# Sums of squares from GpSimd to VectorE, and the last norm of two token groups applied by token after the transposes

## The edit

From norm 3 on, ScalarE writes the first square of a norm into the norm's PSUM bank, and VectorE adds the other seven to it there (the last addition writes `acc`); GpSimd adds only for norms 0 to 2. For groups 1 and 2, norm 7 is no longer applied on the transposed layout: GpSimd multiplies the FFN output by its per-feature coefficient in place, the sum over partitions gives one number per token (token on the partition), TensorE transposes the residual and the multiplied output into two PSUM banks, ScalarE copies one with the token's factor as scale, and VectorE adds the other. Six banks hold three such pieces; the SP queue loads the residual. The estimates and due times change (`STRETCH`, `SLACK`), and the transposes of group 0 are planned before the product `TURNED_BY`, the first of the last step but one in the list.

```diff
+TURNED_BY = (len(STEPS) - 2, 0, 0)
+SUMS_ON_DVE = 3
...
+def on_pool(g, n):
+    return n < SUMS_ON_DVE
+
+
+def by_token(g, n):
+    return g > 0 and n == 7
...
+            op("PE", "main", key, cost, *los, *free, ("clo", STEPS[s][0], i, COMBO_PARTS - 1) if first else None,
+               ("turned", 0, N_TURNS - 1) if (s, j, i) == TURNED_BY else None)
...
     def norm(chain, g, n, squares):
         before, held = ACC_BEFORE[g, n], BANK_BEFORE[g, n]
         for m in range(1, KT):
-            op("POOL", (chain, g), ("acc", g, n, m), pool_time(GT), squares[0], squares[m],
-               ("inv", *before, INVERSES - 1) if before and m == 1 else None)
-        op("PE", (chain, g), ("sum", g, n), 0.7, ("acc", g, n, KT - 1), ("used", *held) if held else None,
+            if on_pool(g, n):
+                op("POOL", (chain, g), ("acc", g, n, m), pool_time(GT), squares[0], squares[m],
+                   ("inv", *before, INVERSES - 1) if before and m == 1 else None)
+            else:
+                op("DVE", ("accs", g), ("acc", g, n, m), dve_time(GT, True), squares[0], squares[m],
+                   ("inv", *before, INVERSES - 1) if before and m == KT - 1 else None)
+        op("PE", (chain, g), ("sum", g, n), 0.35 if by_token(g, n) else 0.7, ("acc", g, n, KT - 1), ("used", *held) if held else None,
            ("mtake", MODS_BEFORE_TURN[g, n]) if (g, n) in MODS_BEFORE_TURN else None,
            ("turned", 0, N_TURNS - 1) if (g, n) == (1, 7) else None)
+        if by_token(g, n):
+            op("DVE", (chain, g), ("inv", g, n, INVERSES - 1), 0.5, ("sum", g, n))
+            op("ACT", (chain, g), ("root", g, n), ROOT - 0.4, ("inv", g, n, INVERSES - 1))
+            return
         op("ACT", (chain, g), ("root", g, n), ROOT, ("sum", g, n))
         for i in range(INVERSES):
-            op("DVE", (chain, g), ("inv", g, n, i), 0.65, ("root", g, n))
+            op("DVE", (chain, g), ("inv", g, n, i), 0.73, ("root", g, n))

     def squares(chain, g, n, after):
+        held = None if on_pool(g, n) else BANK_BEFORE[g, n]
         for m in range(KT):
-            op("ACT", (chain, g), ("sq", g, n, m), act_time(GT), *after(m))
+            op("ACT", (chain, g), ("sq", g, n, m), act_time(GT), *after(m), ("used", *held) if held and m == 0 else None,
+               ("mtake", MODS_BEFORE_TURN[g, n]) if m == 0 and (g, n) in MODS_BEFORE_TURN else None,
+               ("turned", 0, N_TURNS - 1) if m == 0 and (g, n) == (1, 7) else None)
         return [("sq", g, n, m) for m in range(KT)]

...
+STRETCH = {"junction": 2.0, "first": 1.4, "combo": 2.0, "tsum": 1.4, "mods": 2.5, "last": 5.6, "accs": 1.7,
+           ("last", 0): 6.0, ("turned", 0): 20.0}
+SLACK = {"sum": -1.0, "add": -0.5, "gsum": -1.5, "copy": 2.5, "fresh": 2.0, "take": 0.5}
...
+            for g in (NG - 1, 1):
+                sp.wait_ge(done, DONE["P", STEP_OF[1, 1][-1], HB - 1, A22])
+                sp.wait_ge(x_stored[g], 16 * 4)
+                t0, t1 = norm_cols(g, 7)
+                sp.dma_start(over_hi[g][:, :, 0:t1 - t0], scratch_x[:, :, t0:t1]).then_inc(x_loaded[g], 16)
...
+                if n and not by_token(g, n):
                     pe.matmul(spread_of(g, n), ones[:, :], acc[:, g % 2, 0:t], start=True, stop=True
...
-                    b = T_BANK if g == 0 else i
-                    pe.wait_ge(x_new[g], KT * 3 + 4 * (i // 3 + 1))
+                    b, c0 = T_BANK, i % 3 * P
                     if g == 0:
                         if i:
                             pe.wait_ge(t_freed[0], i)
                     else:
                         pe.wait_ge(added, len(ADDED_NO))
-                        if g == 1:
-                            pe.wait_ge((t_freed_dve if i % 2 else t_freed)[NG - 1], i // 2 + 1)
+                        pe.wait_ge(x_loaded[g], 16 * 4)
+                        if piece_before(g, i):
+                            v, x = piece_before(g, i)
+                            pe.wait_ge(t_freed_dve[v], x + 1)
+                        b = piece_bank(g, i)
+                        for c in range(4):
+                            pe.transpose(bank[b + 1][:, c * P:(c + 1) * P], over_hi[g][:, 4 * (i // 3) + c, c0:c0 + P], ident)
+                    pe.wait_ge(x_new[g], KT * 3 + 4 * (i // 3 + 1))
                     for c in range(4):
                         last = pe.transpose(bank[b][:, c * P:(c + 1) * P], ycols(g, 7, 4 * (i // 3) + c, t0, t0 + P), ident)
                     last.then_inc(t_ready[g], 1)
...
+                out = norm_squares_of(g, n)[:, m, 0:t1 - t0]
+                if m == 0 and not on_pool(g, n):
+                    out = spread_of(g, n)
+                    if BANK_BEFORE[g, n]:
+                        act.wait_ge(*norm_used(*BANK_BEFORE[g, n]))
+                    if (g, n) in MODS_BEFORE_TURN:
+                        act.wait_ge(mod_taken, MOD_TAKE_NO[MODS_BEFORE_TURN[g, n]])
+                    if (g, n) == (1, 7):
+                        act.wait_ge(t_freed[0], N_TURNS)
+                act.activation(out, ycols(g, n, m, t0, t1), ACT.Square).then_inc(squares[g], 1)
...
-                for i in range(0, N_TURNS, 1 if g == 0 else 2):
+                for i in range(N_TURNS):
                     yield
                     act.wait_ge(t_ready[g], i + 1)
                     if g:
+                        act.wait_ge(rstd_ready[g], 8)
                         dst = last_stage[:, (NG - 1 - g) * N_TURNS + i, :]
-                        act.activation(dst, bank[i][:, :], ACT.Copy).then_inc(t_freed[g], 1)
+                        act.activation(dst, bank[piece_bank(g, i)][:, :], ACT.Copy, scale=var[:, g, i % 3:i % 3 + 1]
+                                       ).then_inc(t_freed[g], 1)
...
+                if by_token(g, 7):
+                    yield
+                    norm_begin(g)
+                    return
                 yield from norm_inverse(g)
                 yield from post_norm(g, 1, 3)

             def turned(g):
-                for i in range(1, N_TURNS, 2):
+                for i in range(N_TURNS):
                     yield
                     dve.wait_ge(t_ready[g], i + 1)
-                    dve.tensor_copy(last_stage[:, (NG - 1 - g) * N_TURNS + i, :], bank[i][:, :]).then_inc(t_freed_dve[g], 1)
+                    dve.wait_ge(t_freed[g], i + 1)
+                    x = last_stage[:, (NG - 1 - g) * N_TURNS + i, :]
+                    dve.tensor_tensor(x, x, bank[piece_bank(g, i) + 1][:, :], ALU.add).then_inc(t_freed_dve[g], 1)
+
+            def norm_accs(g):
+                for n in range(SUMS_ON_DVE, 8):
+                    t, done_at = width(g, n), None
+                    for m in range(1, KT):
+                        yield
+                        dve.wait_ge(squares[g], KT * n + m + 1)
+                        if done_at is not None:
+                            dve.wait_ge(dve_step, done_at)
+                        total, last = spread_of(g, n), m == KT - 1
+                        before = ACC_BEFORE[g, n]
+                        if last and before:
+                            dve.wait_ge(var_ready[before[0]], before[1] + 1)
+                        ins = dve.tensor_tensor(acc[:, g % 2, 0:t] if last else total, total, norm_squares_of(g, n)[:, m, 0:t], ALU.add)
+                        if last:
+                            ins.then_inc(acc_ready[g], 1)
+                        else:
+                            done_at = mark(ins)
...
+            def gains(g):
+                for m in range(KT):
+                    yield
+                    pool.wait_ge(mod_taken, MOD_TAKE_NO[COEFS_FROM[7]])
+                    pool.wait_ge(squares[g], KT * 7 + m + 1)
+                    x = ycols(g, 7, m, *norm_cols(g, 7))
+                    pool.tensor_scalar(x, x, coef[:, 1, 3, m, LAT_C:LAT_C + 1], None, ALU.mult).then_inc(x_new[g], 1)
```

More of the change, by code:

```diff
@@ L541, in work @@
             first = s == STEP_OF[STEPS[s][0], 1][0] and j == 0
-            op("PE", "main", key, cost, *los, *free, ("clo", STEPS[s][0], i, COMBO_PARTS - 1) if first else None)
+            op("PE", "main", key, cost, *los, *free, ("clo", STEPS[s][0], i, COMBO_PARTS - 1) if first else None,
+               ("turned", 0, N_TURNS - 1) if (s, j, i) == TURNED_BY else None)
         elif kind == "out":
@@ L720, in after_layer @@
         sq = squares(chain, g, n, lambda m: [("add", last_out(layer, g, m)), *free])
-        load(chain, g, n, ("acc", g, n, KT - 1) if g == 0 else ("P", STEP_OF[layer, 1][-1], HB - 1, A22))
+        if by_token(g, n):
+            op("SP", "last", ("spload", g), 0.1, ("P", STEP_OF[layer, 1][-1], HB - 1, A22))
+            op("QUEUE", ("loaded", g, n), ("loaded", g, n), 9.0, ("spload", g))
+            for m in range(KT):
+                op("POOL", (chain, g), ("gained", g, m), pool_time(GT), ("sq", g, n, m), ("mtake", COEFS_FROM[n]))
+        else:
+            load(chain, g, n, ("acc", g, n, KT - 1) if g == 0 else ("P", STEP_OF[layer, 1][-1], HB - 1, A22))
         norm(chain, g, n, sq)
```

(66 more changed lines are left out.)

## What the kernel has to compute

```python
def rms_norm(x, g):
    x32 = x.astype(jnp.float32)
    y = x32 * lax.rsqrt(jnp.mean(x32 * x32, axis=-1, keepdims=True) + EPS)
    return (y * g.astype(jnp.float32)).astype(x.dtype)

def swiglu(h, w_in, w_out):
    gate, up = jnp.split(h @ w_in, 2, axis=-1)
    return (jax.nn.silu(gate) * up) @ w_out

def layer_forward(x, cond, p, h0):
    sh1, sc1, g1, sh2, sc2, g2 = modulation(cond, p['mod_w'], p['mod_b'])
    h = rms_norm(x, p['mix_pre_g']) * (1.0 + sc1) + sh1
    ...
    x = x + g1 * rms_norm(y, p['mix_post_g'])
    h = rms_norm(x, p['ffn_pre_g']) * (1.0 + sc2) + sh2
    x = x + g2 * rms_norm(swiglu(h, p['ffn_w_in'], p['ffn_w_out']), p['ffn_post_g'])
    return x, state
```

## Baseline

| quantity | value |
|---|---|
| time, median of 3 | 2259.36 us (2258.95 to 2265.48) |
| profiled execution | 2267.47 us, span 2265.6 us |
| busy PE / PEld | 2167.0 us (96%) / 2098.8 us (93%) |
| busy DVE / ACT / POOL | 1548.5 us (68%) / 1071.4 us (47%) / 1157.9 us (51%) |
| granted TensorE clock, mean | 0.98 |
| HBM traffic | 118 GB/s over the span |

### One profiled run, no edit

The page is one execution under the profiler, slowest core; times in us unless marked ns, Lnnn a source line. Parts: engine busy times, 40 slices in busy tenths (PEclk is TensorE's granted clock), DMA queues, the critical chain, the costliest instruction groups (busy, mean ns, idle before and its releaser), DMA issues. The chain is left out here.

```text
span 2265.6 us, 34962 instructions
## 1 busy us (share of the span) xinstructions
PE 2167.0 (96%) x12194; PEld 2098.8 (93%) x12194; DVE 1548.5 (68%) x2713; ACT 1071.4 (47%) x1874; POOL 1157.9 (51%) x907
## 2 busy tenths in 40 slices
PE   8999999999999989999899999998888999999996
PEld 4998899999999989999899998998888999999995
DVE  5689855575678896878845585787677444554687
ACT  4587862344345644334443355665564333323333
POOL 3500012234445476666476575664647666556662
PEclk9999999999999999999999999999999999999997
DMA  8323233346555534342132224443543221312223
GB/s 293 126 83 106 96 113 141 117 140 204 159 158 178 184 118 144 103 120 91 57 103 64 86 84 148 140 140 120 158 140 117 84 75 57 93 57 63 87 80 139
DMA packets 299885, 270.06 MB, mean 119 GB/s; under 512 B 7433, under 2 KB 283457, under 8 KB 299201
## 3 DMA queue, kind: packets, MB, share of 16 engines
q1 hardware_dynamic: 241184, 189.50, 27.4%
q10 hardware_dynamic: 56800, 68.88, 9.3%
q0 software_dynamic: 1728, 9.44, 1.0%
HBM read 239.47 MB, written 28.32 MB: 118 GB/s over the span
## 5 line engine op out<-in xcount | busy, mean ns | idle before, releaser
L1356 PE MATMUL bank<-hi,ring 128*128 128x384 f32 (+1 forms) x2736 | 758.7, 342 | 39.2 <-POOL ring L3020 20.5
L3020 POOL TENSOR_TENSOR ring<-raw,ring 128x512 fp32r<-128x512 f32 x386 | 517.7, 1361 | 305.4 <-ACT ring L2011 303.5
L1356 PE MATMUL bank<-hid_hi,ring 128*128 128x384 f32 (+1 forms) x2112 | 560.4, 341 | 14.6 <-DVE hid_lo L2645 8.7
L1356 PEld LDWEIGHTS bank<-hi,ring 128*128 128x128 f32 x2736 | 508.1, 191 | 49.1 <-issue 38.1
L1356 PE MATMUL bank<-lo,ring 128*128 128x384 f32 (+1 forms) x1632 | 533.8, 340 | 4.6 <-DVE ring L2607 4.6
L2011 ACT ACTIVATE ring<-raw 128x512 fp32r<-128x512 f32 x496 | 294.6, 624 | 407.5 <-PE bank L1356 316.2
L1356 PEld LDWEIGHTS bank<-hid_hi,ring 128*128 128x128 f32 x2112 | 388.7, 190 | 19.3 <-issue 15.0
L1356 PE MATMUL bank<-hid_lo,ring 128*128 128x384 f32 (+1 forms) x1056 | 357.1, 338 | 0.0
L1356 PEld LDWEIGHTS bank<-lo,ring 128*128 128x128 f32 x1632 | 309.2, 191 | 6.5 <-issue 5.7
L1356 PE MATMUL bank<-t_part,ring 128*128 128x384 f32 x1584 | 296.6, 335 | 1.7 <-POOL ring L3020 1.7
L1356 PEld LDWEIGHTS bank<-t_part,ring 128*128 128x128 f32 x1584 | 276.3, 188 | 2.6 <-issue 2.3
(11 more groups left out here) (211 smaller groups left out, 3274.4 us busy)
## 6 DMA issues: line engine op xcount, KB each, us to landing
raw<-in_l_ffn_w_in SPq DMA_DIRECT2D x176, 512.0 KB, 5.2
raw<-in_l_ffn_w_out SPq DMA_DIRECT2D x44, 1024.0 KB, 5.0
mod_quarter<-in_l_mod_w ACTq DMA_DIRECT2D x112, 256.0 KB, 2.9
raw<-in_l_mod_w SPq DMA_DIRECT2D x14, 1024.0 KB, 6.1
over_hi<-residual ACTq DMA_DIRECT2D x6, 1536.0 KB, 8.4
raw<-in_l_w_in SPq DMA_DIRECT2D x8, 1024.0 KB, 5.4
mod_stage<-in_l_mod_w SPq DMA_DIRECT2D x6, 1024.0 KB, 12.7
raw<-in_l_w_out SPq DMA_DIRECT2D x6, 1024.0 KB, 5.3
```

The costliest lines, as they stand in the source:

```text
L1356: last = pe.matmul(out, w, x, start=start and n == 0, stop=stop and n == len(steps) - 1)
L3020: pool.tensor_tensor(low, src, high, ALU.subtract).then_inc(seg_lo_pool, 1)
```

## Forecast, written ahead of the run

TensorE was taken to bound the kernel up to the last products and VectorE the tail behind them. From 2259 us, 14 us for the tail and 5 us net for the moved sums gave 2240 us, 8 in 10 between 2222 and 2255 us.

## Measured

Change in run time: -2.6%.

The changed kernel takes 2201.31 us (median of 4, 2200.95 to 2202.54) against 2259.61 us before; the ratio is 0.9737, interval 0.972 to 0.9754. The forecast was 2240 us, at least 2222 us.

A forecast was written before the change was run, and what follows sets the result against it.

The forecast's parts named there:

- the tail's mechanism: Behind the last products VectorE bounds the old tail; the change leaves transposes, one scaled copy and one addition there.
- 14 us for the tail: After the last addition of products: last row ready 14.5 to 19.5 us behind it, not 31; saves 11.5 to 16.5.
- 5 us for sums of squares moved to VectorE: Mid-kernel, norms 3 to 7: moving 105 additions from GpSimd to VectorE saves 5 us net of TensorE's waits.
- 8 us less waiting for GpSimd's low parts: Mid-kernel: of TensorE's 24.6 us of waits for GpSimd's low parts, about 8 us come back.
- 3 us more for VectorE's: Mid-kernel: TensorE's waits for VectorE's low parts, 13.9 us before, grow by 3 us.
- twelve pieces of eight transposes: In the new tail: at 1.5 us each 18 us; with gaps closed and clock held, nearer 1.1 us and 13 us.
- the 5.1 us that the forecast left as they were: At the end of the span: the store behind the last row takes the remaining 5.1 us.
- The other side: Mid-kernel: first squares on ScalarE and fuller VectorE delay high and low parts, doubling 38 us of waits: 2283 us; slower 0.06.

## Review

### Why the prediction was wrong

The direction was right and the tail's mechanism too; the size was off by a factor of three, and the step that failed is the sum itself. It had two terms, 14 us for the tail and 5 us for sums of squares moved to VectorE, and none for the new due times (`STRETCH` and `SLACK` in the diff), by which the order of work on every engine is planned. The main cause of the measured gain is that this new order, together with the moved sums, takes 38.5 us out of the stretch ahead of the tail: with these two, the early transposes of group 0 and the old tail the kernel took 2220.9 us against 2259.4 us.

**The due times had no term.** Given to the kernel before by themselves, the new due times make it 18.0 us faster (2259.4 to 2241.3 us). Put back to the old ones in the changed kernel, they cost 35.0 us, and taking only the six slacks out of the changed kernel costs 37.9 us. The slacks bring VectorE's work for the pair (groups 1 and 2) forward: in the changed kernel it is busy 103 us between 510 and 640 us, without the slacks 72, and TensorE waits 1.7 us between 600 and 900 us, without them 14.5. This turn from group 0 to the pair accounts for 22 of the 38 us. A new order adds and removes no instruction, so rows of costs don't show its gain. What the profile of before did show is how much there was to win: from 400 us to the last product 65 us of waits and 58 us at half of the granted clock, an estimated loss of 29 us, with VectorE idle in 44% of 510 to 640 us and busy in 86% of the 150 us behind it.

**The sums were sized as they are alone.** The forecast gave 5 us for them, net: 8 us less waiting for GpSimd's low parts and 3 us more for VectorE's. The sums alone, with the old due times and the old tail, measured 3.4 us. On top of the new due times they are worth 20.4 us (2241.3 to 2220.9 us). Both figures include the early transposes of group 0, which are a small part: with the additions on GpSimd and the new due times, these transposes and the norm by token together moved the start of the last product by 1.2 us, from 2202.7 to 2201.4. By the traces from 400 us to the last product, the sums with the old due times take 5.7 us off TensorE's waits for GpSimd's low parts and leave its waits for VectorE at 34 us; on top of the new due times they take off 6.5 us behind GpSimd and 6.2 us behind VectorE (25.6 to 19.4), and the time at half clock falls from 41 to 27 us. That the new order makes the room that the additions need on VectorE would explain this; no run shows it by itself. So the term was right for a kernel that the change is not.

**The tail was 14 us in the forecast and 19.6 us on the chip** (the old tail put back alone in the changed kernel: 2220.9 us). The forecast charged twelve pieces of eight transposes at 1.1 to 1.5 us each, the upper price from the last 32 transposes of before at 0.19 us each; 5.1 of the 6.2 us of those ran at half of the granted clock. In the new tail TensorE transposes with hardly a gap, busy 11.9 of 12.1 us, the granted clock stays at 1.00, its upper level of 2.4 GHz, and 96 transposes take 12.0 us, 1.0 us a piece. In the old tail TensorE was busy 11.5 of 23.9 us between 2234.8 and 2258.7 us, and the granted clock was 0.50, its lower level. The Trainium skill's page "TensorE: Matmul & The Clock Gate" (Part 1: The HAM clock gate) has just these two levels, 1.2 GHz for an idle array and 2.4 GHz for a busy one; the two tails agree with it in the levels. The last store also ends 2.6 us behind the last row in place of the 5.1 us that the forecast left as they were; no run shows why it is shorter.

**The tail also needs the sums.** On the new due times, the norm by token (with the early transposes of group 0) gave 7.3 us where the additions were left on GpSimd (2241.3 to 2234.1 us): GpSimd then has them and the multiplications to do, and TensorE waits 7.45 us for its sum. With the additions on VectorE it gave 19.6 us.

**The other side did not come.** The fear was that ScalarE, waiting in order for a PSUM bank before a first square, would hold up the high parts, and a fuller VectorE its low parts. The waits for the ring went from 24.6 to 18.9 us behind GpSimd and from 13.9 to 3.5 us behind VectorE. With the old due times and the old tail they fell as well, to 18.9 and 9.2 us.

Counted one on top of the other, due times, sums and tail give 18.0, 20.4 and 19.6 us, 58.0 in all. Taken out one at a time they cost 35.0, 32.7 and 19.6 us. Both are measured; neither is the share of a part. Due times and tail do not need each other: with both put back the kernel took 2255.7 us, 54.4 us more, where one by one they cost 35.0 and 19.6. It is the sums that each of them goes with. Which of the six slacks does the work was not tried, nor the slacks without the new stretches.

### What to carry to other kernels

In a kernel whose engines run fixed orders, a change of priorities has no row of its own: bound it by the waits of the bottleneck engine and by its time at the lower clock, and do not leave it at zero. Price a move of work from one engine to another with the order that goes with it; here the same 105 additions were worth 3.4 us or 20.4 us. And when single undoings add up to more than the gain, say that some of the parts need each other instead of dividing it up, and undo them in pairs to see which.

### What the runs showed of the hardware

VectorE's additions onto PSUM are steady, 542 to 575 ns for all 105, while 108 additions of GpSimd took 990 to 1463 ns in the kernel before, and the splits of 128x768 on VectorE, with both inputs in SBUF, took 940 to 2045 ns in the changed one. The Trainium skill's page "SBUF — State Buffer" (SBUF: two separate sides) says that VectorE and GpSimd share one pair of ports as an exclusive lock, for which an operation of VectorE with two SBUF inputs contends with one of GpSimd that reads SBUF. By that an addition with one input in PSUM stays out of it. The spreads agree with that; no run here kept GpSimd quiet to show it by itself.

Waits cost twice: where TensorE's waits from 400 us to the last product fell from 65 to 39 us, the stretches at half of the granted clock fell from 58.0 to 20.5 us, and the 2736 products of the largest group became cheaper by 6 us with no change to them. In all eight kernels measured here the two go together: the three with 39 to 52 us of waits were at half clock for 20 to 34 us, the five with 53 to 65 us for 41 to 58 us.
